# Other staging buffers, another spread of the products and another order of loads in a gated convolution and attention trunk

## The chip, the cores and the metric

The kernel runs on all 8 cores of one Trainium2 chip, each core on one sequence of the batch, with no traffic between the cores. The time is that of the slowest core, in device microseconds (us).

## The reference

For one sequence x of 2048 tokens by 1024 features and its conditioning vector c:

```
m = silu(c) @ mod_w + mod_b                 # shift, scale, gate: 3 x 1024 (a), 2 x 1024 (kv), 3 x 1024 (b)
h = rmsnorm(x, g) * (1 + scale) + shift
# layer a, short gated convolution
b_gate, c_gate, u, z = split(h @ w_in, 4)
y = b_gate * conv3(c_gate * u) * silu(z)
x = x + gate * (y @ w_out)
# shared keys and values, then layer b: stick-breaking attention, 16 heads of 64
k, v = split(h_kv @ w_kv);  q, z = split(h_b @ w_qz)
x = x + gate_b * ((attention(q, k, v) * silu(z)) @ w_out_b)
return rmsnorm(x, g_final)
```

The modulation m for all eight groups of 1024 values is a matrix-vector product with 8192 x 1024 fp32 weights (32 MB), the same on every core.

## The kernel before

Everything lies transposed, features on the partitions; the tokens are cut in four tiles of 512 columns (`TT`). x stays in SBUF in fp32 (`xT`), its normalized bf16 copy in `xn`.

**Modulation.** The weights come as 64 chunks of 512 KB (`modT`). VectorE multiplies each chunk with silu(c) and sums it in one instruction (L898, a "product" below) into one column of `mod`. `CHUNKS` sets the order: the scales of layer a first, then its shifts, then its gates (the products 16 to 23, "gate chunks"), then the groups of the other layers. In this text chunks are counted in that order. SP issues their loads, each when the product that last used the buffer is done (`s_red` counts products). The buffers lie in places that are used later: buffers 0 to 3 in the part of `xT` for tile 3, buffers 4 and 5 in the part of `xn` for tile 3. Up to chunk 35 the six go round (`NSTG`), from chunk 36 (`XSTG`) on only the two in `xn`, since x of tile 3 has to come into `xT` (POOL issues it in four pieces from block 13 on, L454). On SP's queue x of tile 1 comes ahead of chunk 16, x of tile 2 ahead of chunk 21. 16 products are done before the first block.

**The convolution.** 32 blocks: block k is tile k // 8 and one eighth of the features, k % 8. TensorE makes four groups of eight matmuls (L655) into six banks of PSUM in turn; ScalarE evacuates the first (L804), the third (L806) and the fourth (L814), and scales (L808); VectorE multiplies the second (L1046), adds two taps (L1052, L1059) and makes the gated product yj (L1066), for which POOL has multiplied two factors (L457). Between these four VectorE places other work by tables of block numbers: `REDUCES` says how many products a block has, `NORMALIZE` in which block the next tile is normalized (eight instructions L920), `OUTS` in which block the output projection of a finished tile is done, two of its eight parts in each of four blocks. Such a part is eight matmuls (L562) behind the second, third or fourth group, and one residual add on VectorE (L936); all parts use one bank, so a part's matmuls wait for the add of the part before. The first add needs the bias add that ends the gates' modulation (L905, after product 23). `SQUARES` says in which blocks ScalarE squares a tile (L768), and one block later TensorE sums the squares by a matmul with ones (L549) behind a group. When all 64 products are done, VectorE adds the bias to 40 columns, makes the tables of the later layers (L908, L912, L1077), then goes on; that is at the end of block 22.

**Loads by POOL.** The weights of layer a for block 0 to 7 (`wA`, L441), its output weights `wAo` behind the gate product of block 3 (L462). In blocks 25 to 30 POOL normalizes tiles 0 and 1 for layer b (L470). In the blocks 29 to 31 the first weights of layer b are prepared: TensorE's bias matmuls (L605, L610) behind block 29, VectorE's copies (L950, L951) and the folds of the norm weights (L956) in blocks 30 and 31.

**The front and the attention.** Between the blocks and the attention `plan.front` interleaves the projections of the first pair of heads (L617, L626), the last tile's output parts, squares, sums and its normalization (L930). Then come 160 units of attention, with ScalarE's exponentials (L877, L862, L867), VectorE's products (L1089 to L1111) and the projections of the next heads, by a plan of due times. The change leaves them as they are.

The two tables that it rewrites read:

```
REDUCES = {8: 4, 9: 4, 10: 4, 11: 4, 12: 4, 13: 3, 15: 3, 16: 3, 17: 4, 18: 4, 19: 4, 20: 4, 21: 3}
OUTS = {8 * tt + k0 + i: (tt, 2 * i, 2 * i + 2) for tt, k0 in ((0, 10), (1, 9), (2, 9)) for i in range(4)}
```

## Time and profile before

| | |
|---|---|
| median of 3 runs | 1137.02 us |
| lowest and highest run | 1134.56 and 1239.96 us |
| profiled execution, span of the slowest core (core 1) | 1136.3 us |
| spans of the eight cores | 1126.1 to 1136.3 us |
| busy on core 1: TensorE, VectorE, ScalarE, GpSimd | 968.2, 903.7, 780.4, 99.9 us |
| DMA traffic | 73.13 MB |

The span goes from the first to the last instruction of a core; the runs' times include what lies around it, 0.7 us between this span and the median. PE is TensorE, DVE VectorE, ACT ScalarE, POOL GpSimd, SP the engine that issues most DMAs. The blocks run from about 71 to 371 us, the front to about 432 us, the attention and the end to the end of the span. A wait is idle time of an engine with the instruction that ended it ("<-"). `xT_sb<-modT` is a chunk's load into buffers 0 to 3, `xn_sb<-modT` one into the others. L98 stands for line 98 of the kernel.

### The profile page before, as it was taken

To read this page: it belongs to the slowest core of one execution; us is meant where nothing else is said; L and a number is where in the kernel's file an instruction comes from. 1 tells how busy PE (TensorE), PEld (TensorE's weight loads), DVE (VectorE), ACT (ScalarE), POOL (GpSimd) and SP (SyncE) were. 2 spreads that over 40 slices of the span, in tenths; PEclk is the share of its full clock that TensorE was granted. 3 is DMA by queue.
4 is the path that set the end of the run, shared out by engine and by line. 5 is a ranking of instruction groups with operands and counts; after the bars stand their busy time and mean duration, and the time that the engine had idled before them with its cause. 6 is when DMAs were issued, how large, how long until landed. Compare 5 with 4: busy or idle time off the path is not lost.

```text
span 1136.3 us, 19272 instructions; the slowest of 8 cores (1126.1 to 1136.3 us)
## 1 busy us (share of the span) xinstructions
PE 968.2 (85%) x6112; PEld 408.5 (36%) x6112; DVE 903.7 (80%) x1531; ACT 780.4 (69%) x935; POOL 99.9 (9%) x111
## 2 busy tenths in 40 slices
PE   0379979899899877888998988989989999888886
PEld 0035434334344444323333433433334334332222
DVE  0553778788556555999999999999999999978886
ACT  0225414326545326899999999998999998976783
POOL 0023201111165000000000000000000000000000
PEclk9989989989999989999999999999999999999998
DMA  8979973565040012020001020020020020102013
GB/s 207 223 180 173 233 229 121 160 193 158 0 75 1 1 19 38 1 38 1 2 3 36 2 35 4 1 38 1 2 38 1 1 39 1 20 1 75 35 40 148
DMA packets 27490, 73.13 MB, mean 64 GB/s; under 512 B 2176, under 2 KB 2176, under 8 KB 27392
## 3 DMA queue, kind: packets, MB, share of 16 engines
q1 hardware_dynamic: 19904, 48.83, 13.6%
q0 software_dynamic: 7488, 23.07, 11.7%
q8 instruction: 52, 0.85, 0.3%
...
## 4 chain that ended last, share of the span: by engine, by line
PE 48%; ACT 17%; DVE 13%; issue 13%; DMA 8%; DVEq 0%; ACTq 0%; SPq 0%
PE ps L655 11%; PE ps L617 8%; DMA xT_sb<-modT 5%; ACT scratch_sb L877 5%; PE ps L562 4%; PE ps L692 4%; PE ps L568 4%; PE ps L626 4%; ACT scratch_sb L867 4%; PE ps L723 3%; ACT scratch_sb L862 3%; DMA xn_sb<-modT 3%; PE ps L706 3%; PE ps L729 2%; PE ps L684 2%
## 5 line engine op out<-in xcount | busy, mean ns | idle before, releaser
L877 ACT ACTIVATE scratch_sb<-ps 128x2048 bf16<-128x2048 f32 (+1 forms) x160 | 274.1, 1713 | 52.1 <-PE ps L729 27.8
L617 PE MATMUL ps<-xn_sb,wch_sb 128*128 128x512 bf16 x768 | 185.1, 385 | 20.9 <-DVE scratch_sb L980 6.4
L1105 DVE TENSOR_TENSOR scratch_sb<-scratch_sb 128x2048 bf16<-128x2048 bf16 (+1 forms) x160 | 178.0, 1113 | 4.0 <-ACT scratch_sb L862 3.7
L655 PE MATMUL ps<-xn_sb,scratch_sb 128*128 128x512 bf16 x768 | 176.4, 380 | 0.0
L867 ACT ACTIVATE scratch_sb<-scratch_sb 128x1024 bf16<-128x1024 bf16 (+1 forms) x160 | 157.6, 985 | 0.0
L862 ACT ACTIVATE scratch_sb<-ps 128x1024 bf16<-128x1024 f32 (+1 forms) x160 | 151.2, 945 | 9.0 <-PE ps L692 9.0
L1089 DVE TENSOR_SCALAR scratch_sb<-scratch_sb 128x2048 bf16<-128x2048 bf16 (+1 forms) x160 | 101.7, 635 | 34.4 <-ACT scratch_sb L877 34.3
L617 PEld LDWEIGHTS ps<-xn_sb,wch_sb 128*128 128x128 bf16 x768 | 69.2, 98 | 123.7 <-issue 55.3
L692 PE MATMUL ps<-scratch_sb,cst_sb 128*128 128x512 bf16 (+1 forms) x320 | 89.5, 361 | 24.4 <-ACT scratch_sb L867 23.6
L655 PEld LDWEIGHTS ps<-xn_sb,scratch_sb 128*128 128x128 bf16 x768 | 74.8, 98 | 89.2 <-issue 1.8
L723 PE MATMUL ps<-scratch_sb 64*128 64x512 bf16 (+1 forms) x640 | 90.7, 361 | 15.1 <-ACT scratch_sb L877 15.1
L1111 DVE TENSOR_TENSOR scratch_sb<-scratch_sb 128x1024 bf16<-128x1024 bf16 (+1 forms) x160 | 101.0, 631 | 0.3
L1093 DVE TENSOR_TENSOR scratch_sb<-scratch_sb 128x1024 bf16<-128x1024 bf16 (+1 forms) x160 | 101.0, 632 | 0.1
L706 PE MATMUL ps<-scratch_sb 128*64 128x512 bf16 (+1 forms) x640 | 94.1, 374 | 0.0
L655 PE MATMUL ps<-xn_sb,wch_sb 128*128 128x512 bf16 x256 | 66.2, 414 | 16.4 <-DVE xn_sb L920 15.8
L684 PE MATMUL ps<-scratch_sb,cst_sb 128*128 128x512 bf16 (+1 forms) x256 | 70.4, 357 | 10.2 <-ACT scratch_sb L862 10.1
L806 ACT ACTIVATE scratch_sb<-ps,scratch_sb 128x512 f32<-128x512 f32 x32 | 22.0, 688 | 73.1 <-PE ps L655 73.0
L898 DVE SCALAR_TENSOR_TENSOR xn_sb<-xn_sb,scratch_sb 128x1024 f32<-128x1024 f32 x40 | 51.5, 1300 | 19.5 <-DMA xn_sb<-modT 19.5
L457 POOL TENSOR_TENSOR scratch_sb<-scratch_sb 128x512 f32<-128x512 f32 x32 | 45.7, 1428 | 238.6 <-ACT scratch_sb L814 238.6
L768 ACT ACTIVATE scratch_sb<-xT_sb 128x512 bf16<-128x512 f32 x64 | 35.4, 619 | 43.6 <-DMA xT_sb<-xT 23.2
L1100 DVE TENSOR_SCALAR scratch_sb<-scratch_sb 128x1024 bf16<-128x1024 bf16 (+1 forms) x160 | 62.8, 392 | 0.1
L626 PE MATMUL ps<-wch_sb,xn_sb 128*128 128x128 bf16 x1024 | 62.7, 219 | 0.0
...
## 6 DMA issues: line engine op xcount, KB each, us to landing
xn_sb<-modT SPq DMA_DIRECT2D x40, 512.0 KB, 4.3
xT_sb<-modT SPq DMA_DIRECT2D x24, 512.0 KB, 14.0
wch_sb<-wB POOLq DMA_DIRECT2D x16, 512.0 KB, 6.5
xT_sb<-xT SPq DMA_DIRECT2D x3, 2048.0 KB, 28.0
scratch_sb<-wA POOLq DMA_DIRECT2D x12, 512.0 KB, 13.7
outT<-xT_sb SPq DMA_DIRECT2D x3, 2048.0 KB, 7.2
wch_sb<-wA POOLq DMA_DIRECT2D x4, 512.0 KB, 11.8
xT_sb<-xT POOLq DMA_DIRECT2D x4, 512.0 KB, 5.7
```

The lines of the kernel that those rows point to most:

```text
L617: m = e.matmul(bank(t), lhsT=wch[:, buf, kc, g * 128:(g + 1) * 128], rhs=xn[:, t.tt, kc, :], start=(kc == 0), stop=(kc == 7))
L626: m = e.matmul(bank(t)[:, ii * 128:(ii + 1) * 128], lhsT=xn[:, t.tt, kc, k0:k0 + 255:2], rhs=wch[:, buf, kc, 128:256], start=(kc == 0), st ...
L655: i = e.matmul(ps[:, (4 * k + gi) % 6, :], lhsT=WCH(j)[:, kc, g * 128:(g + 1) * 128], rhs=xn[:, tt, kc, :], start=(kc == 0), stop=(kc == 7))
L692: i = e.matmul(ps[:, 4 + hh, c0_of(u):TT], lhsT=U, rhs=DLb[:, u % NL, hh, c0_of(u):TT], start=first(u), stop=True, skip_group_check=True)
L706: i = e.matmul(ps[hs, 6, c0_of(u):TT], lhsT=Vt[:, jh % 2, 2 * b + par, hs], rhs=Xb[:, u % NX, par, hh, c0_of(u):TT], start=first(u) and pa ...
L723: i = e.matmul(ps[:, 2 * par + hh, c0_of(u):TT], lhsT=kT[hs, jh % 2, k0:k0 + 255:2], rhs=qT[hs, jh % 2, qt * TT + c0_of(u):(qt + 1) * TT], ...
L862: e.activation(out=Pb[:, u % 2, :, c0:TT], in_=ps[:, 4:6, c0:TT], func=AF.Exp, scale=-1.0).then_inc(s_P, 1)
L867: e.activation(out=DLb[:, u % NL, :, c0:TT], in_=DLb[:, u % NL, :, c0:TT], func=AF.Ln, bias=1.0, scale=1.0).then_inc(s_L, 1)
L877: e.activation(out=Xb[:, u % NX, :, :, c0:TT].rearrange("p a b c -> p (a b) c"), in_=ps[:, 0:4, c0:TT], func=AF.Exp, scale=0.125).then_inc ...
L1089: e.tensor_scalar(out=X, in0=X, scalar1=EMAX, scalar2=None, op0=ALU.min).then_inc(s_min, 1)
L1093: e.tensor_tensor(out=DLb[:, v % NL, :, c0_of(v):TT], in0=Xv[:, 1], in1=Xv[:, 0], op=ALU.add).then_inc(s_D, 1)
L1105: e.tensor_tensor(out=Xs, in0=Xs, in1=Pb[:, s % 2, None, :, c0s:TT].to_broadcast([128, 2, 2, TT - c0s]), op=ALU.mult).then_inc(s_A, 1)
```

## The change

1. `STAGES` gives each chunk its buffer. The first 30 chunks use the six buffers as before. Chunks 30 to 53 use four: 4 and 5 and two new ones, 6 and 7, in the part of `xn` for tile 0. The last ten use 8 and 9 (the part of `xn` for tile 1), and 6 and 7 once more. A new buffer's first load waits until TensorE is through with that tile (`s_g[3]`). Tile 3's x now waits for product 28 instead of 36 and is issued from block 14 on.
2. x of tile 2 is issued ahead of chunk 24 instead of chunk 21.
3. The 48 products of the blocks stand in blocks 8 to 25 instead of 8 to 21, at most four in one.
4. Tile 0's output parts stand in blocks 11 to 13 (3, 3, 2) instead of 10 to 13, tile 2's in 25 to 27 instead of 25 to 28. Tile 2 is normalized in block 15 instead of 14, tile 3 in 21 instead of 22; the squares of tile 2 come one block later, those of tile 3 one earlier.
5. The bias add of the groups 3 to 7 is cut in two: groups 3 to 6 and the tables at the end of block 23, group 7 at the end of block 25. The add of layer b waits for the last.
6. The output weights of layer a are loaded behind block 6's gate product instead of block 3's.
7. The first bias matmuls of layer b come behind block 28, its copies and folds in three blocks, 29 to 31, six or four at a time.
8. POOL's normalizations wait for the last products that used their place.

```diff
-NSTG, XSTG = 6, 36
+STAGES = [i % 6 for i in range(30)] + [(6, 7, 4, 5)[i % 4] for i in range(24)] + [8, 9, 6, 7, 8, 9, 8, 9, 8, 9]
+NSTG = 10
+LAST_IN = {b: max(i for i in range(64) if STAGES[i] == b) for b in range(NSTG)}
+XIN_AFTER = max(i for i in range(30) if STAGES[i] < 4) + 1
...
-REDUCES = {8: 4, 9: 4, 10: 4, 11: 4, 12: 4, 13: 3, 15: 3, 16: 3, 17: 4, 18: 4, 19: 4, 20: 4, 21: 3}
+REDUCES = {8: 2, 9: 3, 10: 3, 11: 2, 12: 4, 13: 4, 14: 3, 16: 3, 17: 4, 18: 4, 19: 3, 20: 3, 22: 2, 23: 2, 24: 3, 25: 3}
...
-SQUARES = {1: 3, 2: 11, 3: 19, 4: 22, 5: 25, 6: 29}
+SQUARES = {1: 3, 2: 12, 3: 18, 4: 22, 5: 25, 6: 29}
...
-NORMALIZE = {6: 1, 14: 2, 22: 3}
+WO_LOAD = 6
+NORMALIZE = {6: 1, 15: 2, 21: 3}
...
-            return xn[:, 3, 4 * (b - 4):4 * (b - 3), :].rearrange("p a b -> p (a b)").bitcast(F32).rearrange("p (a b) -> p a b", a=2)
+            tt, b = (3, 0, 1)[(b - 4) // 2], b % 2
+            return xn[:, tt, 4 * b:4 * (b + 1), :].rearrange("p a b -> p (a b)").bitcast(F32).rearrange("p (a b) -> p a b", a=2)
...
-                elif i == 21:
+                elif i == 24:
                     x_in(2)
-                if XSTG <= i < XSTG + 2:
-                    w.wait_ge(s_red, XSTG)
-                elif i >= XSTG:
-                    w.wait_ge(s_red, i - 1)
-                elif i >= NSTG:
-                    w.wait_ge(s_red, i - NSTG + 1)
+                if freed_at(i) > 0:
+                    w.wait_ge(s_red, freed_at(i))
+                elif buf_of(i) >= 6:
+                    w.wait_ge(s_g[3], 8 if buf_of(i) < 8 else 16)
...
-                if k == 29:
+                if k == 28:
                     part(plan.front_prep[:1])
...
-                if k == 30:
-                    part(plan.front_prep[1:6])
-                elif k == 31:
-                    part(plan.front_prep[6:10])
+                if k >= 29:
+                    part(plan.front_prep[1 + 3 * (k - 29):4 + 3 * (k - 29)])
...
-                elif k == 22:
-                    add_bias(3, 8)
+                elif k == 25:
+                    add_bias(7, 8)
+                elif k == 23:
+                    add_bias(3, 7)
```

What moves shows in the order of the instructions. First VectorE around the first residual add. Before, from the gated product of block 9 on (the last row of that block), through block 10: L905 is the bias add of the gates, L936 a residual add, L898 a product, the rest the block's own operations.

```order
L1066 TENSOR_TENSOR scratch_sb<-scratch_sb 128x512
L905 TENSOR_TENSOR mod_sb<-mod_sb,vecs_sb 128x8
L1046 SCALAR_TENSOR_TENSOR scratch_sb<-ps,scratch_sb 128x512
L936 SCALAR_TENSOR_TENSOR xT_sb<-ps,mod_sb,xT_sb 128x512
L898 SCALAR_TENSOR_TENSOR xT_sb,mod_sb<-xT_sb,scratch_sb 128x2x512 x2
L1052 SCALAR_TENSOR_TENSOR scratch_sb<-scratch_sb,vecs_sb 128x512
L936 SCALAR_TENSOR_TENSOR xT_sb<-ps,mod_sb,xT_sb 128x512
L1059 SCALAR_TENSOR_TENSOR scratch_sb<-scratch_sb,vecs_sb 128x512
L898 SCALAR_TENSOR_TENSOR xT_sb,mod_sb<-xT_sb,scratch_sb 128x2x512 x2
L1066 TENSOR_TENSOR scratch_sb<-scratch_sb 128x512
```

In the changed kernel the same bias add stands at the end of block 10; these rows go from the second half of block 10 through block 11 (L904 is a product, L911 the bias add, L942 a residual add, L1051, L1057, L1064 and L1071 the block's own operations).

```order
L1064 SCALAR_TENSOR_TENSOR scratch_sb<-scratch_sb,vecs_sb 128x512
L904 SCALAR_TENSOR_TENSOR xn_sb,mod_sb<-xn_sb,scratch_sb 128x1024 x2
L1071 TENSOR_TENSOR scratch_sb<-scratch_sb 128x512
L911 TENSOR_TENSOR mod_sb<-mod_sb,vecs_sb 128x8
L1051 SCALAR_TENSOR_TENSOR scratch_sb<-ps,scratch_sb 128x512
L942 SCALAR_TENSOR_TENSOR xT_sb<-ps,mod_sb,xT_sb 128x512
L904 SCALAR_TENSOR_TENSOR xT_sb,mod_sb<-xT_sb,scratch_sb 128x2x512
L1057 SCALAR_TENSOR_TENSOR scratch_sb<-scratch_sb,vecs_sb 128x512
L942 SCALAR_TENSOR_TENSOR xT_sb<-ps,mod_sb,xT_sb 128x512
L1064 SCALAR_TENSOR_TENSOR scratch_sb<-scratch_sb,vecs_sb 128x512
L942 SCALAR_TENSOR_TENSOR xT_sb<-ps,mod_sb,xT_sb 128x512
L904 SCALAR_TENSOR_TENSOR xT_sb,mod_sb<-xT_sb,scratch_sb 128x2x512
```

The first add has moved from block 10 into block 11, and block 11 has three adds and two products where block 10 had two adds and four products.

Next SP's queue around x of tile 2 (`xT_sb<-xT 128x8x512`), from chunk 16 on, with the semaphores on which the issues wait (`s_red` counts products). Before:

```order
L529 DMA xn_sb<-modT 128x1024 [waits s_w6,s_red]
L529 DMA xn_sb<-modT 128x1024 [waits s_red]
L529 DMA xT_sb<-modT 128x2x512 [waits s_red] x3
L512 DMA xT_sb<-xT 128x8x512
L529 DMA xT_sb<-modT 128x2x512 [waits s_red]
L529 DMA xn_sb<-modT 128x1024 [waits s_red] x2
```

In the changed kernel:

```order
L535 DMA xn_sb<-modT 128x1024 [waits s_w6,s_red]
L535 DMA xn_sb<-modT 128x1024 [waits s_red]
L535 DMA xT_sb<-modT 128x2x512 [waits s_red] x4
L535 DMA xn_sb<-modT 128x1024 [waits s_red] x2
L520 DMA xT_sb<-xT 128x8x512
L535 DMA xT_sb<-modT 128x2x512 [waits s_red] x4
```

x of tile 2 stood behind chunk 20 and in front of chunks 21 to 23; now chunks 16 to 23 stand in front of it and chunk 24 behind.

Last VectorE in blocks 14 and 15, from the first instruction of block 14 to the last products of block 15. Before (L920 is the normalization):

```order
L1046 SCALAR_TENSOR_TENSOR scratch_sb<-ps,scratch_sb 128x512
L920 SCALAR_TENSOR_TENSOR xn_sb<-xT_sb,der_sb,scratch_sb 128x512 x3
L1052 SCALAR_TENSOR_TENSOR scratch_sb<-scratch_sb,vecs_sb 128x512
L920 SCALAR_TENSOR_TENSOR xn_sb<-xT_sb,der_sb,scratch_sb 128x512 x3
L1059 SCALAR_TENSOR_TENSOR scratch_sb<-scratch_sb,vecs_sb 128x512
L920 SCALAR_TENSOR_TENSOR xn_sb<-xT_sb,der_sb,scratch_sb 128x512 x2
L1066 TENSOR_TENSOR scratch_sb<-scratch_sb 128x512
L1046 SCALAR_TENSOR_TENSOR scratch_sb<-ps,scratch_sb 128x512
L898 SCALAR_TENSOR_TENSOR xn_sb,mod_sb<-xn_sb,scratch_sb 128x1024
L1052 SCALAR_TENSOR_TENSOR scratch_sb<-scratch_sb,vecs_sb 128x512
L1059 SCALAR_TENSOR_TENSOR scratch_sb<-scratch_sb,vecs_sb 128x512
L898 SCALAR_TENSOR_TENSOR xn_sb,mod_sb<-xn_sb,scratch_sb 128x1024 x2
```

In the changed kernel, to the end of the normalization (L926) in block 15:

```order
L1051 SCALAR_TENSOR_TENSOR scratch_sb<-ps,scratch_sb 128x512
L904 SCALAR_TENSOR_TENSOR xn_sb,mod_sb<-xn_sb,scratch_sb 128x1024
L1057 SCALAR_TENSOR_TENSOR scratch_sb<-scratch_sb,vecs_sb 128x512
L1064 SCALAR_TENSOR_TENSOR scratch_sb<-scratch_sb,vecs_sb 128x512
L904 SCALAR_TENSOR_TENSOR xn_sb,mod_sb<-xn_sb,scratch_sb 128x1024 x2
L1071 TENSOR_TENSOR scratch_sb<-scratch_sb 128x512
L1051 SCALAR_TENSOR_TENSOR scratch_sb<-ps,scratch_sb 128x512
L926 SCALAR_TENSOR_TENSOR xn_sb<-xT_sb,der_sb,scratch_sb 128x512 x3
L1057 SCALAR_TENSOR_TENSOR scratch_sb<-scratch_sb,vecs_sb 128x512
L926 SCALAR_TENSOR_TENSOR xn_sb<-xT_sb,der_sb,scratch_sb 128x512 x3
L1064 SCALAR_TENSOR_TENSOR scratch_sb<-scratch_sb,vecs_sb 128x512
L926 SCALAR_TENSOR_TENSOR xn_sb<-xT_sb,der_sb,scratch_sb 128x512 x2
```

The three products of block 15 stand in block 14, the normalization of block 14 in block 15 behind them; block 16 has three products in both.

## Rows read from the trace of the kernel before

**Rows 1.** windows of core 1; us busy (instructions) of each engine, PEclk, DMA share, GB/s

```profile
460.00:990.00 530.00, 478.76 (x3448) 195.16 (x3447) 503.84 (x902) 497.83 (x504) 8.92 (x16) 0.99 0.08 14
```

**Rows 2.** waits of PE, 66 to 460 us: us in total, times, longest us

```profile
PE ps L562 <- DVE xT_sb L936: 16.1, 3, 7.1
PE ps L617 <- DVE xn_sb L930: 6.3, 1, 6.3
...
PE ps L549 <- ACT scratch_sb L768: 3.2, 2, 2.6
...
PE ps L562 <- DVE scratch_sb L951: 1.8, 1, 1.8
```

**Rows 3.** chain that ended last: start us, us, what

```profile
156.75 3.57 PE ps L562 x8
160.32 6.00 PE ps L655 x24
...
295.39 3.27 PE ps L655 x8
```

**Rows 4.** timeline, DVE, blocks 9 and 10: start us, us, instruction [idle before <-releaser]

```profile
149.55 1.23 DVE L898 SCALAR_TENSOR_TENSOR xT_sb<-xT_sb,scratch_sb 128x1024 f32<-128x1024 f32 x1 [4.33 <-DMA xT_sb<-modT]
...
155.87 0.74 DVE L936 SCALAR_TENSOR_TENSOR xT_sb<-ps,mod_sb,xT_sb 128x512 f32<-128x512 f32 x1
```

**Rows 5.** timeline, SP, its DMA issues

```profile
109.78 0.72 SPq L512 DMA_DIRECT2D xT_sb<-xT  x1
```

**Rows 6.** DMA issues between 110.5 and 111 us: count, KB each, us to landing

```profile
xT_sb<-modT SPq DMA_DIRECT2D x1, 512.0 KB, 38.9
```

**Rows 7.** DMA issues of the whole run: count, KB each, median us to landing

```profile
xn_sb<-modT SPq DMA_DIRECT2D x40, 512.0 KB, 4.3
...
xT_sb<-xT SPq DMA_DIRECT2D x3, 2048.0 KB, 28.0
scratch_sb<-wA POOLq DMA_DIRECT2D x12, 512.0 KB, 13.7
...
scratch_sb<-wAo POOLq DMA_DIRECT2D x6, 256.0 KB, 26.3
```

**Rows 8.** timeline, POOL, blocks 3 and 6

```profile
100.05 3.20 POOL L462 DMA_DIRECT2D scratch_sb<-wAo  x6
...
122.95 1.30 POOL L457 TENSOR_TENSOR scratch_sb<-scratch_sb 128x512 f32<-128x512 f32 x1 [7.26 <-ACT scratch_sb L814]
```

**Rows 9.** timeline, PE, blocks 14, 16 and 17

```profile
195.55 13.98 PE L655 MATMUL ps<-xn_sb,scratch_sb 128*128 128x512 bf16 x64
209.37 10.52 PE L655 MATMUL ps<-xn_sb,wch_sb 128*128 128x512 bf16 x48
...
229.78 1.01 PE L562 MATMUL ps<-scratch_sb,wo_sb 128*128 128x512 bf16 x2 [6.43 <-DVE xT_sb L936]
```

**Rows 10.** timeline, DVE, starts of blocks 14, 15, 16 and the add of 17

```profile
199.89 0.75 DVE L1046 SCALAR_TENSOR_TENSOR scratch_sb<-ps,scratch_sb 128x512 f32<-128x512 f32 x1 [0.40 <-ACT scratch_sb L804]
...
210.08 0.74 DVE L1046 SCALAR_TENSOR_TENSOR scratch_sb<-ps,scratch_sb 128x512 f32<-128x512 f32 x1
...
218.14 0.75 DVE L1046 SCALAR_TENSOR_TENSOR scratch_sb<-ps,scratch_sb 128x512 f32<-128x512 f32 x1
...
228.89 0.74 DVE L936 SCALAR_TENSOR_TENSOR xT_sb<-ps,mod_sb,xT_sb 128x512 f32<-128x512 f32 x1
```

**Rows 11.** waits of DVE, 210 to 229 us: us in total, times, longest us

```profile
DVE xn_sb L898 <- DMA xn_sb<-modT: 4.0, 3, 2.2
```

**Rows 12.** timeline, DVE and ACT, block 23

```profile
291.98 0.74 DVE L1046 SCALAR_TENSOR_TENSOR scratch_sb<-ps,scratch_sb 128x512 f32<-128x512 f32 x1
...
292.82 0.72 ACT L808 ACTIVATE scratch_sb<-scratch_sb,vecs_sb 128x512 f32<-128x512 f32 x1 [3.60 <-DVE scratch_sb L1046]
```

**Rows 13.** line L898: duration ns min/median/max, first and last start us

```profile
L898 DVE SCALAR_TENSOR_TENSOR xn_sb<-xn_sb,scratch_sb x40: 1208/1224/2295, 42.8 to 279.6; 128x1024 f32<-128x1024 f32 x40
```

**Rows 14.** timeline, DVE, folds of block 31

```profile
366.74 2.66 DVE L956 TENSOR_SCALAR wch_sb<-wch_sb,der_sb 128x256 bf16<-128x256 bf16 x8
```

20 lines of the change are left out of this document (12 added, 8 removed).

## The prediction

> **What bounds the kernel now.** I read the table by stage first. In the attention part, by far the longest stretch (the 530 us of [rows 1]), VectorE is busy 503.84 us and ScalarE 497.83 us; the change touches none of its instructions, so I count it as fixed. What is left is the gated convolution, 32 blocks, and the short front behind it. There TensorE is the bound: eight matmuls of 512 columns follow one another every 1.73 us (64 of them start at 195.55 and the next group at 209.37, [rows 9]), so a block of 32 costs 6.9 us, each output projection of eight 1.73 us more. Then I read whom TensorE waits for between 66 and 460 us [rows 2]: 16.1 us for the residual adds L936 (three times, the longest 7.1), 6.3 for L930, 3.2 for the squares L768 (twice, 2.6 at most) and 1.8 for L951. Last I read, wait by wait, what VectorE did before it released TensorE.
>
> The first wait of 7.1 us ends when TensorE starts again at 156.75 [rows 3]. VectorE made the add at 155.87. Ahead of it stand the products of modulation chunks 16 to 23 (numbered in the order in which they are used), and the product of chunk 21 sat 4.33 us waiting for its load [rows 4]. That load took 38.9 us to land [rows 6], because SP had issued the 2 MB of tile 2's x in front of it, at 109.78 [rows 5]. The second wait is 6.43 us, up to 229.78 [rows 9]: block 17's add came at 228.89 [rows 10], behind the normalization of tile 2 in block 14 and six products in blocks 15 and 16, which waited 4.0 us for chunks in three places [rows 11]. In those blocks only two buffers are in use. The third and fourth waits, one of 2.6 us among them, are for squares: ScalarE idled 3.60 us for L1046 of block 23, which VectorE reached at 291.98 after normalizing tile 3 and making the tables of the later layers in one block [rows 12]. After each long wait TensorE is slow for a moment: eight matmuls take 3.57 or 3.27 us instead of 1.73, and the 24 after the first wait 6.00 instead of 5.2 [rows 3]. So the first wait costs 7.1 + 1.8 + 0.8 = 9.7 us, the second, with the same 1.8 behind it, 8.2, the squares 3.2 + 1.5 = 4.7.
>
> **Part 1: gate chunks first, tile 0's output one block later.** The eight products 16 to 23 stood in blocks 8 and 9 (4 + 4), now in 8 to 10 (2 + 3 + 3). The first add moves from block 10 to 11. TensorE reached the first output projection at 156.75 - 7.1 - 1.73 (one group) - 1.73 (the projection) = about 146.2; now a whole block comes first, so at 153.1. It needs the first add finished when it wants the second projection, at 153.1 + 1.7 + 1.7 = 156.5. VectorE: 155.87 less the 4.33 of waiting is 151.5; block 10's own four operations now come before the add and cost 3.5 us (a block of three products, 8.1, less 0.9 of waiting and three times 1.22, Part 3), so it starts at 155.0 and ends at 155.7. That is 0.8 us early: the wait goes, 9.7 us saved, if chunks 21 to 23 are there. They are: nothing big is ahead of them on SP's queue now. What is late next is chunk 24, behind x of tile 2. x goes out when product 17 is done, about 141, and chunk 24 is needed at 156. Bounds: an x tile lands in 28.0 us [rows 7], 13 too late, or, with the queues as good as empty then, soon enough. But the products of the gate chunks no longer depend on it, and block 11 has the slack of three projections (5.2 us), so at most 7.8 of it could reach TensorE. I take 0, the queue being empty of weights by then, and keep 7.8 as the far end.
>
> **Part 2: the output weights three blocks later.** POOL issued six of the eight from 100.05 on, in 3.20 us [rows 8], behind block 3's product of gates. Now they go behind block 6's, which ended at 122.95 + 1.30 = 124.25 [rows 8], and eight issues take 4.3 us: the last at 128.6. They landed in 26.3 us (median, [rows 7]), with chunks and x beside them; that gives 154.9 against a need at 153.1, so a wait of 1.8 us. Other end: the 13.7 of the layer's other weights [rows 7] gives 142.3, no wait. The chunks that shared the engines with them are in before they start, so I take 0, the nearer to 13.7, and keep 1.8.
>
> The Trainium skill ("DMA: Bandwidth & Descriptors", Issuing engines are not separate DMA queues) says that transfers issued by different engines run on the same 16 DMA engines and interleave. By it the reordering moves bytes and saves none, and the 2 MB of x are still in somebody's way; the sum by it is Part 1's far end, 7.8 us less gain. The trace agrees: the chunk with x in front took 38.9 us, the later ones 4.3 [rows 6, 7].
>
> **Part 3: four buffers from chunk 30 on, products over blocks 8 to 25.** The 4.0 us of [rows 11] go: with four buffers a chunk is asked for four products ahead, some 10 us at four products a block, against a landing of 4.3 us for these chunks [rows 7]. The second wait doesn't go whole. A block with a normalization took VectorE 10.2 us (199.89 to 210.08) and a block with three products 8.1 with 0.9 of waiting (210.08 to 218.14), [rows 10]; TensorE takes 6.9 for each. The normalization moves from block 14 to 15, products 3, 0, 3 instead of 0, 3, 3 in blocks 14 to 16. VectorE is in step before block 15 (block 14: 7.1 against 6.9 + 0.9 for the squares' sums), and starts it 4.35 us after TensorE does, as it started block 14 (199.89 - 195.55). Its add of block 17 ends at 4.35 + 10.2 + 7.1 + 0.7 + 0.7 = 23.05 after TensorE began block 15. TensorE wants it at two blocks, two groups, a projection and a group, 13.8 + 3.5 + 1.7 + 1.7 = 20.7. A wait of about 2.3 us stays, with a slow moment of 0 to 1.8 after it (the 2.6 us wait had one, I take 0.8). Saved: 8.2 - 3.1 = 5.1.
>
> **Part 4: tile 3's normalization in block 21, the tables in 23.** They no longer add up in one block. The same lag comes back, though: block 22's L1046 starts 4.35 + 10.2 - 6.9 = 7.65 us after TensorE began block 22. ScalarE's multiply, copy, last evacuation and first square behind it take, from the start of L1046 on, 2.9 us (in block 23 from 291.98 to the matmul of 0.5 us that ends at 295.39, [rows 3, 12]), so the square is there at 10.6 and wanted one block and one group on, at 8.6. A wait of 2.0 stays, with 0.5 for a slow moment (bounds 0 and 1.5). None in block 24: block 23's L1046 comes at about 14 of the same count, its last matmul group ends at 16.7, and the squares wait for that group anyway. Saved: 4.7 - 2.5 = 2.2.
>
> **Part 5: the front's folds over three blocks.** Eight folds in block 31 took 2.66 us [rows 14]; six now, so 0.7 us less on the path to L951, for which TensorE waited 1.8. Saved 0.7; bounds 0 and 1.8. The new waits (POOL on products 58 and 64 before it overwrites xn, VectorE on the fifth bias add) are passed long before: the products end in block 25, POOL's second normalization starts in 28.
>
> **Sum.** 9.7 + 5.1 + 2.2 + 0.7 = 17.7 us. The profiled execution has a span of 1136.3 us; the median of the runs is 1137.0, so 0.7 lies around it. 1137.0 - 17.7 = 1119.3 us. The 6.3 us wait for L930 is a chain of its own (sum, add, square, normalize) and stays.
>
> **Rivals.** (a) Nothing is left of the second wait and the squares' wait: VectorE's blocks are shorter than the two that I measured, since both held waits for others. 1119.3 - 3.1 - 2.5 = 1113.7, with all of L951's wait 1112.6. For it: the block of 10.2 us has waits inside. Against it: they come from the other engines' work in the block, which recurs. (b) VectorE stays late. A product takes 1224 ns as a rule and 2285 at worst [rows 13]. Products now stand in 16 blocks where they stood in 13, each with one multiply of POOL; if two more collisions of 1.1 us fall into blocks 15 to 17 and one into 22, and the slow moments come, Part 3 gives 5.1 - 2.1 - 1.0 = 2.0 and Part 4 nothing: 1137.0 - 9.7 - 2.0 - 0.7 = 1124.6; with chunk 24 late by Part 1's far end 1132.4.
>
> The Trainium skill ("GPSIMD Engine Reference", Specifications) says that GpSimd's SBUF interfaces are shared with VectorE, with contention when a VectorE instruction has two SBUF inputs, as a product has. By it spreading the products costs up to three more doublings, (b)'s direction.
>
> (c) Slower than before: the output weights land late. TensorE waits for all eight before its first projection. At the longest landing of any chunk, 38.9 us [rows 6], they come at 167.5, 14.4 late, and 3.3 of the gain is left: 1133.7. It decides from 17.7 us late on, a landing of 42.2; at 60 us they are 35.5 late and the time is 1119.3 + 35.5 = 1154.8. Against it: no row shows such a landing, and that of 38.9 had x in front. (d) The gain of core 1 isn't the chip's gain: other cores end sooner, with smaller waits. They then set the time, but what sets them apart is these same waits, so they end together; I see at most 2 us in it.
>
> **How the numbers follow.** The forecast 1119.3 (own range 1115.5 to 1122.5) has 0.50, (a) 0.24, (b) 0.21, (c) 0.05. 2% of 1137.0, about what a measurement of this kernel can tell from no change, is 22.7 us, so faster means below 1114.3. (a) gives that nearly whole and the forecast's lower tail a little: 0.28. Slower means over 1159.7, the far tail of (c): 0.03. Within 2%: 0.69. The range reaches down past (a) to 1110.5, since single waits can be shorter than computed, and up through most of (b), to 1127.5.
>
> **What would show it.** Right: no wait of TensorE over 1 us in block 11, and the first out-projection about 7 us later than before with the second right behind it; about 2 us in block 17; about 2 us in block 23; VectorE waiting for no chunk in blocks 14 and 16 (4.0 in 15 and 16 before); TensorE's first attention matmul about 18 us earlier on core 1. Wrong in Part 1: VectorE waits for chunk 24 in block 11. Wrong in Part 2: TensorE idle ahead of the first L562 with a DMA of wAo as releaser. The whole would be wrong if the attention part, untouched in the code, changed its length.

## The result and the profile after

| | median of the runs | ratio to before, 95% interval |
|---|---|---|
| before | 1136.66 us (20 runs) | |
| changed kernel | 1134.57 us (20 runs) | 0.9979, 0.997 to 0.9988 |

The change gains 2.1 us where 17.7 were forecast. In some executions the cores of one die show a lower granted clock and take longer; such executions, and in e10 such cores, are left out of the ratios, the stages and the medians of the experiments below, and without them the kernel before has a median of 1136.2 us and the changed one of 1134.0. The forecast of 1119.3 us is missed, and so is its range, which ended at 1127.5. The profiled execution of the changed kernel has a span of 1133.1 us on core 0, its slowest; the other cores end between 1123.3 and 1132.5.

**By stage.** Four stages stand between the first of the bias matmuls (L586, L580 before) and the first matmul of the attention (L729, L723 before). They end with tile 1's first output projection (block 17), tile 2's (block 25), the front's first group (L623, L617 before), and the attention. The numbers are worked out from the start rows of these instructions on all eight cores, as means in us. The rest, from there to the end, is 704.4 before and 704.3 after, so the attention kept its length.

| kernel | to tile 1's projection | to tile 2's | to the front | to the attention | sum |
|---|---|---|---|---|---|
| before | 147.8 | 84.9 | 65.1 | 61.2 | 358.9 |
| changed | 153.4 | 74.8 | 68.6 | 61.8 | 358.6 |

Two stages got longer, 5.6 and 3.5 us; the second got 10.1 shorter. So a gain of 10.1 us is in the table, and it is given back in two stages. A part of it has only moved: the wait of block 17 belonged to the second stage, and a wait in block 16, in the first, has taken its place.

**The waits.** First what TensorE waited for on core 0 from 60 to 460 us (us in total, times, longest), the view of [rows 2]:

```profile
PE ps L568 <- DVE xT_sb L942: 8.8, 5, 4.8
PE ps L586 <- DVE derb_sb L918: 6.5, 1, 6.5
PE ps L623 <- DVE xn_sb L936: 6.3, 1, 6.3
PE ps L555 <- ACT scratch_sb L774: 4.0, 3, 1.8
PE ps L661 <- DVE xn_sb L926: 3.7, 4, 2.4
```

Before, on core 1, the adds (L942, L936 before) took 16.1 us and the squares (L774, L768 before) 3.2; the adds are down to 8.8, the squares are up to 4.0, and a wait is there that before did not have: 3.7 us for the normalization, L926. The wait of 6.3 for L936 (L930 before) stays, as the prediction said.

**Block 11.** TensorE's timeline (start us, us, instruction, wait with its releaser), in place of the first wait of [rows 3]:

```profile
154.67 0.59 PE L568 MATMUL ps<-scratch_sb,wo_sb 128*128 128x512 bf16 x2 [0.33 <-DVE xT_sb L942]
...
163.09 1.01 PE L568 MATMUL ps<-scratch_sb,wo_sb 128*128 128x512 bf16 x2 [4.81 <-DVE xT_sb L942]
163.90 2.77 PE L568 MATMUL ps<-scratch_sb 128*128 128x512 bf16 x6
```

VectorE's, same block:

```profile
153.79 0.73 DVE L942 SCALAR_TENSOR_TENSOR xT_sb<-ps,mod_sb,xT_sb 128x512 f32<-128x512 f32 x1
159.68 1.93 DVE L904 SCALAR_TENSOR_TENSOR xT_sb<-xT_sb,scratch_sb 128x1024 f32<-128x1024 f32 x1 [5.15 <-DMA xT_sb<-modT]
...
162.21 0.74 DVE L942 SCALAR_TENSOR_TENSOR xT_sb<-ps,mod_sb,xT_sb 128x512 f32<-128x512 f32 x1
```

The wait of 7.1 us at the first add is gone (0.33). The next add is late instead: the product of chunk 24 stands in front of it and waits 5.15 us for its load. By core that wait is 1.39 to 5.15 us. SP's queue shows why (issues with the time they took):

```profile
106.26 2.92 SPq L535 DMA_DIRECT2D xT_sb<-modT  x4
134.72 3.82 SPq L535 DMA_DIRECT2D xn_sb<-modT  x2
138.59 0.55 SPq L520 DMA_DIRECT2D xT_sb<-xT  x1
140.62 1.72 SPq L535 DMA_DIRECT2D xT_sb<-modT  x1
```

Chunks 18 to 21 go out by 109.2. Chunk 22 can't go before product 17 has freed its buffer, at 134.7, and x of tile 2 stands behind it in the queue: it goes at 138.59, with chunk 24 right behind at 140.62. The DMA engines were all but idle for a stretch before that; from 124 us on the output weights were on them. One row of the view by stretches, its last two columns the DMA share and GB/s:

```profile
120.00:124.00 4.00, 4.00 (x21) 1.78 (x19) 3.80 (x5) 0.72 (x3) 3.23 (x5) 1.00 0.01 2
```

**Block 16.** TensorE, in place of the 48 matmuls in one go of [rows 9]:

```profile
205.74 0.83 PE L661 MATMUL ps<-xn_sb,wch_sb 128*128 128x512 bf16 x2
...
209.65 0.38 PE L661 MATMUL ps<-xn_sb,wch_sb 128*128 128x512 bf16 x1 [2.42 <-DVE xn_sb L926]
210.31 1.25 PE L661 MATMUL ps<-xn_sb,wch_sb 128*128 128x512 bf16 x2 [0.28 <-DVE xn_sb L926]
212.30 11.57 PE L661 MATMUL ps<-xn_sb,wch_sb 128*128 128x512 bf16 x42 [0.74 <-DVE xn_sb L926]
223.71 0.59 PE L568 MATMUL ps<-scratch_sb,wo_sb 128*128 128x512 bf16 x2
```

VectorE in block 15:

```profile
204.65 2.06 DVE L926 SCALAR_TENSOR_TENSOR xn_sb<-xT_sb,der_sb,scratch_sb 128x512 bf16<-128x512 f32 x3
...
207.75 3.07 DVE L926 SCALAR_TENSOR_TENSOR xn_sb<-xT_sb,der_sb,scratch_sb 128x512 bf16<-128x512 f32 x3
...
211.42 1.40 DVE L926 SCALAR_TENSOR_TENSOR xn_sb<-xT_sb,der_sb,scratch_sb 128x512 bf16<-128x512 f32 x2
```

Block 16 is the first of tile 2, and its first group reads all eight parts of the tile that VectorE normalizes in block 15. TensorE is there at 205.74, the eighth part at 212.8. The four waits add up to 3.7 us, and the 42 matmuls behind them take 11.57 us where 42 at full rate take 9.1 (1.73 for eight); the granted clock is 0.50 from 212.3 to 216 us. In the kernel before block 15 lay between the two.

**The end.** TensorE's waits from block 23 on: for the squares in block 23 (before, on core 1, 2.56 us), in block 25 for an add and in blocks 30 and 31 for the squares (all three new), and the last for L957, L951 before, where it was 1.8:

```profile
281.18 0.38 PE L555 MATMUL ps<-scratch_sb,cst_sb 128*128 128x512 bf16 x1 [1.81 <-ACT scratch_sb L774]
...
306.57 0.59 PE L568 MATMUL ps<-scratch_sb,wo_sb 128*128 128x512 bf16 x2 [1.02 <-DVE xT_sb L942]
...
351.06 0.38 PE L555 MATMUL ps<-scratch_sb,cst_sb 128*128 128x512 bf16 x1 [1.31 <-ACT scratch_sb L774]
...
359.85 0.38 PE L555 MATMUL ps<-scratch_sb,cst_sb 128*128 128x512 bf16 x1 [0.86 <-ACT scratch_sb L774]
...
370.48 0.59 PE L568 MATMUL ps<-scratch_sb,wo_sb 128*128 128x512 bf16 x2 [1.45 <-DVE scratch_sb L957]
```

### The profile page after: what moved, and what is told of

Read it like the earlier page. It is cut to its first block, busy times and chain, and to the rows that moved or that the text cites. A ratio compares the mean times of both kernels' runs of the same rounds, so it can differ in the third digit from the quotient of the medians.

```text
span 1133.1 us, 19277 instructions; the slowest of 8 cores (1123.3 to 1133.1 us)
## 1 busy us (share of the span) xinstructions
PE 967.4 (85%) x6112; PEld 408.2 (36%) x6112; DVE 912.2 (81%) x1532; ACT 780.9 (69%) x935; POOL 102.2 (9%) x111
## 4 chain that ended last, share of the span: by engine, by line
PE 52%; ACT 17%; issue 12%; DVE 11%; DMA 5%; SPq 1%; DVEq 0%; ACTq 0%
PE ps L661 14%; PE ps L623 8%; DMA xT_sb<-modT 5%; ACT scratch_sb L883 5%; PE ps L568 5%; PE ps L698 4%; PE ps L632 4%; PE ps L574 4%; ACT scratch_sb L873 4%; PE ps L729 3%; ACT scratch_sb L868 3%; PE ps L712 3%; PE ps L735 2%; PE ps L690 2%; ACT scratch_sb L846 2%
## 5 line engine op out<-in xcount | busy, mean ns | idle before, releaser
L623 PE MATMUL ps<-xn_sb,wch_sb 128*128 128x512 bf16 x768 | 184.7, 384 | 20.7 <-DVE scratch_sb L986 6.4
L623 PEld LDWEIGHTS ps<-xn_sb,wch_sb 128*128 128x128 bf16 x768 | 69.1, 98 | 123.1 <-issue 54.7
L729 PE MATMUL ps<-scratch_sb 64*128 64x512 bf16 (+1 forms) x640 | 91.0, 362 | 15.1 <-ACT scratch_sb L883 15.1
L690 PE MATMUL ps<-scratch_sb,cst_sb 128*128 128x512 bf16 (+1 forms) x256 | 70.5, 357 | 10.2 <-ACT scratch_sb L868 10.1
L812 ACT ACTIVATE scratch_sb<-ps,scratch_sb 128x512 f32<-128x512 f32 x32 | 22.0, 688 | 76.4 <-PE ps L661 76.3
L810 ACT ACTIVATE scratch_sb<-ps,scratch_sb 128x512 f32<-128x512 f32 x32 | 21.8, 681 | 73.0 <-DVE scratch_sb L1041 47.3
L904 DVE SCALAR_TENSOR_TENSOR xn_sb<-xn_sb,scratch_sb 128x1024 f32<-128x1024 f32 x44 | 63.2, 1461 | 6.3 <-DMA xn_sb<-modT 6.3
L774 ACT ACTIVATE scratch_sb<-xT_sb 128x512 bf16<-128x512 f32 x64 | 35.4, 619 | 44.1 <-DVE xT_sb L942 22.1
## 6 DMA issues: line engine op xcount, KB each, us to landing
xT_sb<-modT SPq DMA_DIRECT2D x20, 512.0 KB, 13.7
wch_sb<-wA POOLq DMA_DIRECT2D x4, 512.0 KB, 12.6
```

The costliest lines, as they stand in the source:

```text
L623: m = e.matmul(bank(t), lhsT=wch[:, buf, kc, g * 128:(g + 1) * 128], rhs=xn[:, t.tt, kc, :], start=(kc == 0), stop=(kc == 7))
L729: i = e.matmul(ps[:, 2 * par + hh, c0_of(u):TT], lhsT=kT[hs, jh % 2, k0:k0 + 255:2], rhs=qT[hs, jh % 2, qt * TT + c0_of(u):(qt + 1) * TT], ...
```

## The experiments

The theories: each of the three places costs what its wait says (chunk 24 behind x; tile 2's normalization right ahead of the block that reads it; the new end), and the forecast's gains are there beneath. The rival: VectorE's sum of work bounds the convolution, and a wait that is taken away comes back at the next place where VectorE is waited for. Each kernel was timed against the kernel before on the same chip. On the three chips used, the kernel before had medians of 1135.2 to 1137.0 us, so two medians less than 2 us apart are hardly told apart. Stages are as above, on the mean of the cores of one profiled execution, in us.

| kernel | median | ratio, 95% interval | stage 1 | 2 | 3 | 4 | sum |
|---|---|---|---|---|---|---|---|
| e1 | 1132.96 | 0.9973, 0.996 to 0.9987 | 151.5 | 74.7 | 68.6 | 61.6 | 356.5 |
| e2 | 1128.81 | 0.9934, 0.9913 to 0.9956 | 144.4 | 78.3 | 68.6 | 60.4 | 351.7 |
| e3 | 1129.00 | 0.9943, 0.9925 to 0.9962 | 146.6 | 79.5 | 65.0 | 60.6 | 351.6 |
| e4 | 1134.95 | 0.9985, 0.9972 to 0.9998 | 154.1 | 74.8 | 69.5 | 60.7 | 359.1 |
| e5 | 1124.19 | 0.9888, 0.9872 to 0.9904 | 140.9 | 77.7 | 68.6 | 61.2 | 348.4 |
| e6 | 1120.10 | 0.9859, 0.9842 to 0.9876 | 140.8 | 78.0 | 65.0 | 61.3 | 345.2 |
| e7 | 1123.65 | 0.9887, 0.9869 to 0.9905 | 141.1 | 78.3 | 68.3 | 61.3 | 349.0 |
| e8 | 1130.89 | 0.9945, 0.9929 to 0.9961 | 148.6 | 79.5 | 65.0 | 60.7 | 353.8 |
| e9 | 1118.66 | 0.9841, 0.9822 to 0.9861 | 141.0 | 74.8 | 66.8 | 61.0 | 343.6 |
| e10 | 1127.11 | 0.9917, 0.9891 to 0.9943 | 145.8 | 78.0 | 65.0 | 60.6 | 349.4 |
| e11 | 1126.99 | 0.9919, 0.9891 to 0.9948 | 148.6 | 74.7 | 65.0 | 61.4 | 349.7 |
| e12 | 1116.99 | 0.982, 0.9741 to 0.99 | 140.9 | 74.8 | 65.2 | 60.3 | 341.2 |

The stages of e10 are those of cores 4 to 7, and its median is that of three runs only.

**e1: x of tile 2 behind chunk 21**

```diff
-                elif i == 24:
+                elif i == 22:
                     x_in(2)
```

> The changed kernel with one edit: SP issues x of tile 2 behind modulation chunk 21 (two chunks earlier), so that it no longer stands behind chunk 22's wait for product 17. Theory A (the missed term is x of tile 2 in front of chunk 24): in the changed kernel VectorE waits 5.15 us for chunk 24 in block 11 and TensorE 4.81 behind it, then two slow moments. x should now land before about 140 us, VectorE's wait for chunk 24 falls under 1 us, TensorE's 4.81 to 0.8 at most (my reckoning of Part 1), and with the slow moments 7 to 8 us go: about 1127 us against 1134.6. Rival B (VectorE's sum of work is the bound in the convolution): the wait for chunk 24 goes, but VectorE is no earlier at block 16, TensorE's waits there and in block 17 grow by as much, and the time stays at 1132 to 1135. Rival C (the x transfer collides with the output weights, which land at 124 to 136): the weights land later and the first projection waits; 1130 to 1138.

VectorE's wait for chunk 24 is gone on all cores. Yet the time fell by 1 us only. On core 0 the output weights are late (TensorE, block 11):

```profile
155.94 0.67 PE L568 MATMUL ps<-scratch_sb,wo_sb 128*128 128x512 bf16 x2 [4.72 <-DMA scratch_sb<-wAo]
```

Five of the eight cores pay such a wait. The three that don't (3, 5 and 6) need 148.0, 148.7 and 147.9 us for the first stage, against 153.4 in the changed kernel: the chunk's price is some 5 us. So A holds for the chunk, C for the time. x goes out at 109.71 now, and the output weights behind block 6 share the DMA engines with it. Six of the eight landed in a median of 25.9 us, against 11.2 in the changed kernel (the list of DMA issues, core 0 of each). Whether this collision is the cause, e5 tests.

**e2: e1 with tile 2's normalization in block 14**

```diff
-SQUARES = {1: 3, 2: 12, 3: 18, 4: 22, 5: 25, 6: 29}
+SQUARES = {1: 3, 2: 11, 3: 18, 4: 22, 5: 25, 6: 29}
-NORMALIZE = {6: 1, 15: 2, 21: 3}
+NORMALIZE = {6: 1, 14: 2, 21: 3}
```

and in `REDUCES` the three products of block 14 in block 15.

> The kernel of e1_x_behind_21 with the normalization of tile 2 back in block 14 (as in the kernel before) and block 14's three products in block 15. Theory A (the second missed term is that block 16 reads what VectorE normalizes in block 15): TensorE's four waits for L926 in block 16, together 3.7 us with a slow stretch behind them (7.6 us in all), go, and the add of block 17 is in time or at most 2.3 us late; 4 to 7 us less than e1, about 1121 to 1124. Rival B (VectorE's work is the bound): what goes in block 16 returns as a wait for the adds of block 17, as in the kernel before (6.43 us there); within 1.5 us of e1.

4.2 us less at the median, 4.8 in the sum. The first stage falls by 7.1, and 3.6 come back in the second, as a wait of 2.36 us for the add of block 17. Theory A holds; B is right for half of the stage's gain.

**e3: the four buffers alone, on the kernel before**

```diff
-NSTG, XSTG = 6, 36
+STAGES = [i % 6 for i in range(30)] + [(6, 7, 4, 5)[i % 4] for i in range(24)] + [8, 9, 6, 7, 8, 9, 8, 9, 8, 9]
...
-                    w.wait_ge(s_red, XSTG)
+                    w.wait_ge(s_red, XIN_AFTER)
```

> The kernel before with the staging alone changed: four buffers from chunk 30 on, the placement of products, outputs, normalizations, weights and front as before. If the prediction's reading of the 4.0 us of chunk waits in blocks 15 and 16 was right, they go and the wait of 6.43 us for the adds in block 17 falls to 2.4 us or less with its slow moment left: 4 us off, 1132.7. The first wait of 7.1 stays, since chunk 21 still has x in front. Rival (two buffers hide behind other work, or the products collide with POOL): the chunk waits go and VectorE's products last as much longer; within 1 us of before.

More than expected: 7.4 us at the median (6.5 by the ratio), 7.3 in the sum. The wait of 6.43 us [rows 9], 5.66 to 6.43 by core, is 2.35 to 2.38. That for the squares in block 23, 1.72 to 2.56 by core before, is 1.71 to 1.93, and the second stage fell from 84.9 to 79.5. Of the rest 1.2 us is the first wait, which this edit doesn't remove: it was 5.5 us on the mean of the cores before and is 4.3 here. TensorE on core 0:

```profile
218.92 1.01 PE L566 MATMUL ps<-scratch_sb,wo_sb 128*128 128x512 bf16 x2 [2.36 <-DVE xT_sb L940]
...
282.88 0.38 PE L553 MATMUL ps<-scratch_sb,cst_sb 128*128 128x512 bf16 x1 [1.72 <-ACT scratch_sb L772]
```

The buffers alone are worth some three times the whole change.

**e4: the changed kernel with the end of before**

```diff
-OUTS = {11: (0, 0, 3), 12: (0, 3, 6), 13: (0, 6, 8), 25: (2, 0, 3), 26: (2, 3, 6), 27: (2, 6, 8)}
-OUTS.update({17 + i: (1, 2 * i, 2 * i + 2) for i in range(4)})
+OUTS = {11: (0, 0, 3), 12: (0, 3, 6), 13: (0, 6, 8)}
+OUTS.update({8 * tt + 9 + i: (tt, 2 * i, 2 * i + 2) for tt in (1, 2) for i in range(4)})
...
-                if k == 28:
+                if k == 29:
                     part(plan.front_prep[:1])
...
-                if k >= 29:
-                    part(plan.front_prep[1 + 3 * (k - 29):4 + 3 * (k - 29)])
+                if k == 30:
+                    part(plan.front_prep[1:6])
+                elif k == 31:
+                    part(plan.front_prep[6:10])
```

> The changed kernel with its end of the convolution as before: tile 2's output projection in four blocks 25 to 28 with two sums each, the front's first matmul behind block 29, the folds as five and four in blocks 30 and 31. Theory (the changed end costs): TensorE's waits of 1.02 in block 25, 1.31 in block 30 and 0.86 in block 31 go, the last wait for the folds grows by 0.4 to 0.7: 2 to 4 us faster, about 1132. Rival (these waits are slack given back by TensorE's own time): within 1 us of 1134.6, the wait for L936 in the front being longer by what is saved.

The theory's gain didn't come: the sum is 359.1. The three waits are gone, but with three products each in blocks 24 and 25 another takes their place, and a slow moment behind it (TensorE, core 0, the second part in block 26):

```profile
310.35 1.01 PE L568 MATMUL ps<-scratch_sb,wo_sb 128*128 128x512 bf16 x2 [2.87 <-DVE xT_sb L942]
311.15 2.37 PE L568 MATMUL ps<-scratch_sb 128*128 128x512 bf16 x6
```

So the end and the late products had to be moved together, which e6 does.

**e5: e2 with the output weights behind block 3** (`WO_LOAD` 6 to 3)

> The kernel of e2_norm_in_14 (x of tile 2 behind chunk 21, normalization of tile 2 in block 14) with the output weights issued behind block 3's product of gates, as in the kernel before, instead of block 6's. In e1 and e2 TensorE waited for the weights on several cores (4.7 us on core 0 of e1, 3.6 on core 6 of e2), and the stretch from the first prep matmul to the first output projection was 86.3 us on the mean, 83.6 on undisturbed cores. Theory (late weights and early x collide): this wait goes on all cores, the stretch is 83 to 84.5, the whole up to attention falls from 351.7 to 349 on the mean: about 1126. Rival (the weights now push chunks 16 to 23 back, as the kernel before's did with x): VectorE waits for these chunks in block 8 to 10, TensorE up to 2 us in block 11, and the time stays at 1128 to 1130.

As the theory has it: no core waits for the weights, the first stage is 140.9 on the mean, and the time falls by 4.6 us.

**e6: e5 with the end of before and no product in block 25**

```diff
-REDUCES = {8: 2, 9: 3, 10: 3, 11: 2, 12: 4, 13: 4, 15: 3, 16: 3, 17: 4, 18: 4, 19: 3, 20: 3, 22: 2, 23: 2, 24: 3, 25: 3}
+REDUCES = {8: 2, 9: 3, 10: 3, 11: 3, 12: 4, 13: 4, 15: 3, 16: 3, 17: 4, 18: 4, 19: 4, 20: 4, 22: 2, 23: 3, 24: 2}
```

and `OUTS` and `front_prep` as in e4.

> The kernel of e5_weights_in_3 with three products each moved from blocks 24 and 25 to earlier ones (11: 3, 19: 4, 20: 4, 23: 3, 24: 2, none in 25) and the end of the convolution as in the kernel before (tile 2's projection in blocks 25 to 28 with two sums each, front's first matmul behind block 29, folds in 30 and 31). Theory (the products in blocks 24 and 25 make VectorE late for tile 2's sums; without them the end of before is the shorter one): from the first projection of tile 2 to attention 125.6 us, as in e3 and before, against 129 to 130 in the kernels with the changed end; about 345.5 from the first prep matmul to attention, 1122 to 1124. Rival (VectorE pays in blocks 17 to 20 instead): a wait of 2 us or more for squares or sums in blocks 19 to 23 and no gain over e5.

The text of the expectation says "three products each moved"; by its numbers one goes from block 24 and three from 25. The third stage is 65.0 on every core to 0.2, and the time 1120.1.

**e7: e6 with the changed kernel's end**

> The kernel of e6_front_and_all_by_24 with the changed kernel's end of the convolution (tile 2's projection in three blocks, front's first matmul behind block 28, folds over 29 to 31). Theory (the changed end costs by itself: the squares' sums in blocks 30 and 31 wait 1.3 and 0.9, which buys 0.4 at the folds): 1 to 3 us slower than e6; the wait of 1.02 for the third sum in block 25 goes with the products. Rival (the two ends are worth the same, and only the products in 24 and 25 cost): within 1 us of e6.

The third stage is 68.3, the time 3.6 us more. The third sum in block 25 waits 1.02 us though that block has no product now, and the folds of block 29 stand ahead of VectorE's L1051, for which ScalarE waits in block 29, before it makes the squares that TensorE sums in block 30 (ScalarE's timeline, core 0; in e6 it does not wait for VectorE in block 29):

```profile
335.70 0.72 ACT L814 ACTIVATE scratch_sb<-scratch_sb,vecs_sb 128x512 f32<-128x512 f32 x1 [1.66 <-DVE scratch_sb L1051]
...
336.99 2.18 ACT L774 ACTIVATE scratch_sb<-xT_sb 128x512 bf16<-128x512 f32 x4
```

In return the wait for L957 fell from 1.84 to 1.45. Third stages with the late products are 69.5 (e4, end of before) and 68.6 (e5, changed end), without them 65.0 (e6) and 68.3 (e7): the products cost 4.5 with the one end and 0.3 with the other.

**e8: e3 with the normalization of tile 3 in block 21, the tables in 23**

> The kernel of e3_buffers_alone with the normalization of tile 3 in block 21 and the tables of the later layers in block 23, block 21's three products in block 22 (the prediction's Part 4 alone, on top of the buffers). In e3 the squares' sums of blocks 22 and 23 wait 0.66 and 1.72 us with a slow moment behind. Theory (Part 4 as predicted): one wait of 1.8 us in block 23 and no slow moment; O1 to front falls from 144.5 to 142.5 us: 1127.5 against 1129.5. Rival (a normalization one block earlier only moves the wait, and the products of block 22 add to it): a wait of 2.5 us or more for the squares and no gain.

One wait of 2.16 us took the place of two with 0.66 and 1.72, and the second stage kept its 79.5 on the mean (79.1 on five cores). The rival's side: Part 4's gain, on top of the buffers, is 0.4 us at most. The larger sum comes from the first stage, which this edit does not touch: core 5 waited 9.9 us for its first add, as chunk 21 still has x in front of it here. That first wait goes from 3.7 to 9.9 us over the cores of the kernels that have it.

**e9: e6 with one product less in blocks 15 and 16 each** (15: 2, 16: 2, 22: 3, 24: 3)

> The kernel of e6_front_and_all_by_24 with one product fewer in block 15 and one fewer in block 16 (2 and 2 instead of 3 and 3; 22 to 24 take 3, 3 and 3). In e6 VectorE runs these blocks without a pause in 7.04 and 7.05 us, and TensorE waits 2.36 us for the sum of block 17. Theory (VectorE's own work behind the normalization sets this wait): two products of 1.22 us less take it to 0, with its slow moment; from tile 1's first projection to tile 2's 76 us or less against 78.0, the time 2 to 4 us below e6, about 1117. The later blocks: squares' wait of 1.8 in block 23 as before, since it comes from the normalization in block 21. Rival (the products in 22 to 24 are then too many): the wait for squares grows over 2.5 us, or a wait of over 1 us for the sums of block 25 comes, and the time is that of e6 within 1 us.

The wait in block 17 is gone and the second stage is 74.8 on every core to 0.1. But 1.8 comes back in the third, with 1.03 to 2.10 us by core for a sum in block 25. The sum is 1.6 us less than that of e6 and the median 1.4, which is less than the theory's 2 to 4 and more than the rival allows.

**e10 and e11: one fault of the changed kernel put back into e6.** e10 issues x of tile 2 behind chunk 23; e11 normalizes tile 2 in block 15, with block 15's products in 14.

> The kernel of e6_front_and_all_by_24 with x of tile 2 behind chunk 23 again, as in the changed kernel, and nothing else. Theory (x waits in SP's queue for product 17 and then stands in front of chunk 24): VectorE waits 1 to 6 us for chunk 24 in block 11 and TensorE behind it, by core, as in the changed kernel (mean of tile 0's first to tile 1's first projection 69.6 there against 64.7 in the cores of e1 without another wait); here that stretch becomes 60 to 64 against 57.5, 4 to 7 us more, 1125 to 1128. Rival (that wait needed the output weights issued in block 6, just ahead of it): with the weights earlier x lands in under 14 us, the wait is under 1 us, and the time stays at 1120 to 1121.

> The kernel of e6_front_and_all_by_24 with the normalization of tile 2 in block 15 and three products in block 14, as in the changed kernel, and nothing else. Theory (block 16 reads what block 15 normalizes, and VectorE reaches it 4 us or more behind TensorE): TensorE waits about 3.7 us in block 16 for L926 with a slow stretch behind, tile 0's to tile 1's first projection 64 to 65 us against 57.5; the wait in block 17 goes, so that 3 to 3.5 come back from there to tile 2's projection; net 3.5 to 4.5 us more, about 1124. Rival (VectorE's work sets the total, and where it is waited for does not matter): what is lost in block 16 comes back whole, 1120 to 1121.

In e10 the chunk is late again (VectorE waits 2.21 to 5.78 us for it on five of the six cores that are at full clock in this stretch), though the output weights were issued by 101.2 us and took 27 to land, long before; the rival falls. On core 5:

```profile
159.06 1.23 DVE L904 SCALAR_TENSOR_TENSOR xT_sb<-xT_sb,scratch_sb 128x1024 f32<-128x1024 f32 x1 [4.35 <-DMA xT_sb<-modT]
```

The first stage is 5.0 longer, the sum 4.2 (3.7 against the same four cores of e6). In e11 the first stage is 7.8 longer, the second 3.3 shorter, the sum 4.5 more:

```profile
199.15 0.38 PE L661 MATMUL ps<-xn_sb,wch_sb 128*128 128x512 bf16 x1 [0.28 <-DVE xn_sb L926]
201.95 1.91 PE L661 MATMUL ps<-xn_sb,wch_sb 128*128 128x512 bf16 x3 [2.42 <-DVE xn_sb L926]
204.60 1.68 PE L661 MATMUL ps<-xn_sb,wch_sb 128*128 128x512 bf16 x3 [0.74 <-DVE xn_sb L926]
```

At the median e10 is 7.0 and e11 6.9 us above e6, more than the sums of their profiled executions explain. Over all their executions the span, on the mean of the eight cores, is 5.4 and 6.3 us above e6's 1116.4, so a part of it is that the executions profiled were not the typical ones: that of e11 is its fastest. What sets one execution apart from another stays open.

**e12: e9 with a product moved from block 24 to 11** (11: 4, 24: 2)

> The kernel of e9_two_products_in_15_16 with one product moved from block 24 to block 11 (11: 4, 24: 2). In e9 the stretch from tile 1's first projection to tile 2's fell from 78.0 to 74.8, but that from tile 2's first projection to the front's first group of matmuls grew from 65.0 to 66.8 with a wait of 1.0 for the sums of block 25. Theory (the third product in block 24 makes VectorE late there): that wait goes and the stretch is 65.0 to 65.3 again, 1.5 us less than e9: about 1118. Rival (the three products in 22 and 23 do it, carried over by VectorE): the wait stays at 1.0, and 4 products in block 11 may cost a wait for the sums of block 12: 1119 to 1121.

The third stage is 65.2 again, so the third product of block 24 was it. 1117.0 us, ratio 0.982: faster than both kernels of this study, though by how much is less sure than in the other rows (0.9741 to 0.99). On core 3, its slowest, the second part of block 17 follows the first without a wait:

```profile
210.51 0.59 PE L568 MATMUL ps<-scratch_sb,wo_sb 128*128 128x512 bf16 x2
...
214.19 0.59 PE L568 MATMUL ps<-scratch_sb,wo_sb 128*128 128x512 bf16 x2
```

## Why the prediction missed

Three faults took the gain back. From e6's sum of 345.2, e10 adds 4.2, e11 4.5 and e7 3.8: 357.7, against 358.6 in the changed kernel. Over all executions, by the span on the mean of the cores, they add 5.4, 6.3 and 3.7 us, 15.4 together, where the changed kernel is 12.6 above e6: the prices add up to within 3 us.

Without the faults a gain of the forecast's size is there: e6 takes 1120.1 us, and 1119.3 were forecast. That the two are so close is in part luck. e6 is not the changed kernel without the faults alone: its output weights and its end are where they were before, and its products stand otherwise. From core 1 before (150.7 and 86.3 us) to the mean of e6 the first stage won 9.9 us of the 9.7 forecast and the second 8.3 of 7.3, and Part 5's 0.7 is not in it. On the mean of the cores the gain is 13.7 us, because only three cores had a first wait of 7 us or more before (the others 3.7 to 4.4).

- **Part 1, the first wait: size right, its bound chosen wrong.** Core 1 needed 150.7 us for the first stage, less 9.7 makes 141.0; e5, e6 and e12 show 140.8 to 140.9. What failed is "I take 0" for chunk 24 behind x of tile 2. The far end was 7.8. Core 0 paid 4.81 us and a slow moment, the mean of the cores about 5. The nearest row, 28.0 us for an x tile, spoke for the late side, as the prediction's own 13 us too late says; the chunk issued behind x took 19.0. The prediction put x at about 141, and it went at 138.6; it didn't ask whether x must wait that long. It need not: chunk 22, ahead of it in the queue, held it back, and in e1 it goes at 109.71.
- **Part 2, the output weights: right here, by the fault of Part 1.** They landed in 11.2 us and no core waited. With x in its right place they cost 3.5 us or more on five cores (e1, up to the first projection), and 4.6 at the median (e5 against e2; 3.3 in the sum). The Trainium skill ("DMA: Bandwidth & Descriptors", Issuing engines are not separate DMA queues) says that transfers that different engines issue run on the same 16 DMA engines and interleave. e1's 25.9 against 11.2 us agrees.
- **Part 3, the second wait: the residue right, one reader missing.** The four buffers did what was forecast: no core of the changed kernel waits for a chunk between 165 and 290 us, and in e3 the second stage is 5.4 us shorter, for 5.1 forecast. The residue of 2.3 us in block 17 was worked out for a normalization and products 3 and 3 behind it. Where these stand, in e2, e3 and e6, it is 2.36. The prediction moved the normalization to block 15 and asked only when the add of block 17 comes. Block 16 reads the normalized tile, and by the prediction's own numbers VectorE ends it 4.35 + 10.2 = 14.6 us after TensorE began block 15, and TensorE wants it from 6.9 us on. That step is missing, worth 4.5 us in e11's profiled execution and 6.3 over all. It was no rival either. In the changed kernel block 17 has no wait at all.
- **Part 4, the squares: the residue right, the gain not.** 2.0 us in block 23 were forecast, 1.81 came. But with the buffers alone it is 1.7 to 1.9 already (e3), so Part 4 took credit for what was Part 3's: 0.4 at most was left of 2.2 (e8).
- **Part 5, the end: wrong sign.** Forecast 0.7 saved. The wait for L957 fell by 0.4, and the third sum in block 25 and the squares' sums of blocks 30 and 31 wait 1.02, 1.31 and 0.86 instead: 3.8 us more in the sum (e7 against e6), 3.6 at the median. The prediction counted the folds that leave block 31 and not what VectorE owes ScalarE in the blocks that get them. Nor did it give a price to the six products that the change puts into blocks 24 and 25. The third stage is 65.0 with neither (e6), 68.3 with the new end alone (e7), 69.5 with the late products alone (e4) and 68.6 with both: either would have cost the changed kernel this much, and e4 shows that taking the new end out alone wins nothing.
- **The rivals.** The number nearest to the 1134.6 measured is 1133.7, from (c), late weights; but no core of the changed kernel waited for them, so that is chance. (b) with chunk 24 late gave 1132.4, and for its share in chunk 24 it is right. Its other half, more collisions with GpSimd, is there but is no cause of this size: products took 63.2 + 26.0 us on core 0 after against 51.5 + 29.9 on core 1 before, and e6, with 58.7 + 25.3, still reaches 1120.1. In this pair of kernels that is 7.8 us of VectorE's busy time. No product without a GpSimd instruction beside it lasts over 1.23 us on any core of these kernels; those over 1.3 us, up to 2.30, all have one. The Trainium skill ("GPSIMD Engine Reference", Specifications) says that GpSimd shares its SBUF interfaces with VectorE, with contention for instructions with two SBUF inputs, and these rows agree. (The longest product in [rows 13] is 2295 ns and not 2285, which changes nothing.) (d) is about 4 us where at most 2 were seen in it: before, core 1 needed 363.0 and the mean of the cores 358.9.

VectorE's work as the bound, the rival of the experiments, holds by place: what is won in blocks 15 to 17 is half given back while VectorE lags behind a normalization (e2, e11), and what the end of before would win is given back whole where six products stand in blocks 24 and 25 (e4). It isn't the bound of the whole: e12 does the same 48 products in the blocks, spread otherwise, in 341.2.
